# A hybrid decoder layer on eight cores: the merge gates as three fp32r products, with weights split on ScalarE and GpSimd

## The chip, the cores and the metric

The kernel runs on the 8 cores of one Trainium2 chip. The time is that of the device, in microseconds, from launch to end, of the slowest core. Each core has TensorE (PE, matmuls), VectorE (DVE), ScalarE (ACT), GpSimd (POOL), and SyncE (SP), which here only issues transfers.

## The reference

One layer over a sequence of 1024 tokens with 1024 channels. Cut to what matters here:

```python
hn = _rmsnorm(h, norm_g[l]) * (1.0 + scale[:, None, :]) + shift[:, None, :]
u = hn @ w_in[l]
(ar, ak, av, aw, aa, ag, bq, bf, bi, bg, cq, ck, cv, cg, dx, dg, mg) = jnp.split(u, split_at, -1)
ya = _rwkv7(...) * jax.nn.silu(ag)        # a recurrence with a state of 64x64 for each head
yb = _hgrn2(...) * jax.nn.silu(bg)
yc = _retention(...) * jax.nn.silu(cg)
yd = _rglru(...) * jax.nn.silu(dg)
merge_gates = jax.nn.sigmoid(mg.astype(jnp.float32).reshape(B, T, N_BRANCH, D_MODEL))
branches = (ya, yb, yc, yd)
merged = sum(merge_gates[:, :, b_i] * (branches[b_i] @ w_branch[l, b_i]) for b_i in range(N_BRANCH))
h = h + gate[:, None, :] * (merged @ w_out[l])
return _rmsnorm(h, final_g)
```

`mg` is 4096 columns wide: for each of four branches, a gate of 1024 columns. For 128 tokens the gates are 4 × 8 contraction tiles of 128 by 1024 columns.

## The kernel before

Each core computes 128 of the 1024 tokens, its own ones, the last of its window; the history of the window, up to 896 tokens, is recomputed on each core for the four recurrent branches. It has these stages.

1. The start (0 to 60 us): x is normalised and turned, the modulation vector is computed. The normalised input is kept in two halves, `hn_hi` and `hn_lo`, both of type fp32r, whose sum is the fp32 value; `hn_own` is that sum for the own tokens.
2. The bulk projections (26 to 227 us): 14 column tiles that need all 1024 tokens. Each is three fp32r products, high times high, high times low, low times high, with the weights split into a high half (a cast on GpSimd, `L530`) and a low half (a subtraction on GpSimd, `L532`); the first tiles are split on ScalarE and VectorE.
3. The RWKV recurrence, 8 chunks of 128 tokens on TensorE. A chunk begins with eight turns (`L993`) and the products of keys (`L1022`), then comes a solve in levels: TensorE, VectorE, TensorE, VectorE, with products of 32x32 (`L1044`, `L1058`, `L1067`, `L1076`) and 64x64, and with the state's updates between (`L1102`, `L1117`, `L1118`). Each product waits for VectorE's work on the one before.
4. The tail: output norms, branch outputs, `w_out`, residual, final norm.

What TensorE does between the steps of the recurrence is written out by hand as a generator, `background()`. It yields after each *unit*; its parts are named "early i" and "late i". `fill(n, part)` takes n units unless that part is over, and `finish(part)` takes all that is left of it. A chunk has `fill(3, "early i")` between its key products and the first solve step, then one unit at each wait of the solve. Other engines have their own orders by hand: `early(i)` and `late(i)` on ScalarE list the copies out of the PSUM banks in program order. ScalarE also makes, at each chunk's start, two *time-major copies*, of the turned products in banks 4 and 5 (`[waits a_tm1_done]`), which the first solve steps need.

The background of chunks 2 to 6 is mostly `merge_gate(b, k)`: two units, each one fp32 matmul of `hn_own` (128x128) with half a slab of weights (128x512) into a bank of its own. The 32 slabs of merge gates, 128x1024 of weights each, and the slabs of the other late projections come by `load_slabs` on SP into a ring of four places; a place is loaded again once `s_slab_used` says that TensorE is done with it. Beside these the background has: the turns of own channels, of branch values and keys (`turn_own`, `turn_values`, `turn_keys`, `L702`), the retention and hgrn states (`states`), the scores of both (`ret_scores`, hgrn scores in `L859`), head sums, and `branch(b)`, the branch's output product and, on VectorE, its addition to the merged sum. Gates are numbered 0 to 31 in order of execution (branches 3, 2, 1, 0). After eight gates ScalarE takes the sigmoid out of the banks into `merge_sig`; it needs a table load before it.

## Time and profile before

| | |
|---|---|
| median of 3 runs | 468.18 us (467.7 to 470.81) |
| profiled execution | 467.68 us |
| span of its slowest core, core 5 | 465.8 us |
| spans of the others | 458.8 to 463.9 us |

The profile page and the timelines are of core 5 unless a row says otherwise. A timeline row gives the start and the duration in us from the span's start, the engine, the line of the kernel, operation, output and input tiles, shapes, a count of merged instructions, and in brackets the idle time of the engine before it with what ended it. A matmul of fp32 is recorded as two instructions of the form, of fp32r as one. "PEclk" is the granted clock of TensorE as a share of full speed.

### The profile page before, as it was taken

The page shows a single profiled execution, that of the slowest core. Times are in us where ns is not written, and L with a number is a line of the kernel's source. Part 1 is how long each engine was busy: PE and PEld are TensorE (multiplying, and loading weights), DVE is VectorE, ACT ScalarE, POOL GpSimd, SP SyncE. Part 2 cuts the span into 40 slices and gives each one's busy share as a digit, 9 for nine tenths or more (in the row PEclk, how much of TensorE's full clock was granted, in tenths as well). Part 3 has the DMA queues.
Part 4 walks back from the last instruction along what each step waited for, and adds up shares of the span by engine and source line. Part 5 has one row for each costly group of instructions (what it writes and reads, how often), then busy time and mean ns, then how long its engine had stood idle before and what let it go on. Part 6 is the DMA issues. An engine that isn't in the chain of part 4 may idle for free.

```text
span 465.8 us, 11630 instructions; the slowest of 8 cores (458.8 to 465.8 us)
## 1 busy us (share of the span) xinstructions
PE 436.8 (94%) x5066; PEld 296.5 (64%) x5066; DVE 302.3 (65%) x606; ACT 166.7 (36%) x294; POOL 58.5 (13%) x46
## 2 busy tenths in 40 slices
PE   5997999999999999989999889999999999989884
PEld 5885787888577578867655465555755555545444
DVE  1779792899997996964385553556367364576834
ACT  5733456211713646441305104163161260501212
POOL 0000020077232154611000000000000000000000
PEclk9999799999999999999999979999999999997999
DMA  8998940011105011160157956555155545486221
GB/s 231 303 295 225 300 121 23 1 46 45 46 23 134 25 25 43 47 182 3 29 134 168 287 178 191 179 185 178 48 165 148 145 118 158 138 267 234 90 91 45
DMA packets 37747, 61.64 MB, mean 132 GB/s; under 512 B 3520, under 2 KB 26304, under 8 KB 37696
## 3 DMA queue, kind: packets, MB, share of 16 engines
q1 hardware_dynamic: 36112, 55.59, 40.6%
q10 hardware_dynamic: 1584, 5.31, 3.6%
q8 instruction: 40, 0.66, 0.6%
q14 instruction: 11, 0.09, 0.1%
HBM read 60.36 MB, written 0.52 MB: 131 GB/s over the span
## 4 chain that ended last, share of the span: by engine, by line
PE 80%; ACT 7%; DVE 7%; DMA 3%; issue 2%; SPq 0%; DVEq 0%; ACTq 0%
PE bank L555 23%; PE bank L788 12%; PE bank L803 3%; PE bank L1210 3%; PE bank L1058 3%; PE bank L601 2%; PE bank L1044 2%; PE bank L605 2%; PE bank L610 2%; DMA merged<-in_w_mod 2%; PE bank L702 2%; PE bank L717 2%; PE bank L684 1%; DVE slots L1577 1%; DMA slots<-in_x 1%
## 5 line engine op out<-in xcount | busy, mean ns | idle before, releaser
L788 PE MATMUL bank<-slots,hn_own 128*128 128x512 f32 x128 | 69.6, 637 | 1.3 <-ACT merge_sig L1358 1.3
L555 PE MATMUL bank<-hn_hi,w_hi 128*128 128x512 f32 x160 | 65.8, 412 | 0.0
L555 PE MATMUL bank<-hn_hi,w_lo 128*128 128x512 f32 x160 | 63.3, 396 | 0.0
L555 PE MATMUL bank<-hn_lo,w_hi 128*128 128x512 f32 x160 | 63.2, 395 | 0.0
L530 POOL CAST w_hi<-w_raw 128x512 fp32r<-128x512 f32 x20 | 19.5, 974 | 153.1 <-PE bank L555 87.9
L1307 ACT ACTIVATE slots<-bank 128x512 f32<-128x512 f32 x20 | 12.0, 599 | 68.1 <-PE bank L555 68.1
L555 PEld LDWEIGHTS bank<-hn_hi,w_hi 128*128 128x128 f32 x160 | 30.1, 188 | 8.5 <-issue 1.5
L532 POOL TENSOR_TENSOR w_lo<-w_raw,w_hi 128x512 fp32r<-128x512 f32 x20 | 35.0, 1748 | 1.6
L555 PEld LDWEIGHTS bank<-hn_hi,w_lo 128*128 128x128 f32 x160 | 30.1, 188 | 7.3
L555 PEld LDWEIGHTS bank<-hn_lo,w_hi 128*128 128x128 f32 x160 | 30.1, 188 | 7.2 <-issue 0.7
L1514 ACT ACTIVATE slots<-stage,tab 128x128 f32<-128x128 f32 x16 | 5.6, 394 | 75.3 <-DVE stage L2107 75.3
L1358 ACT ACTIVATE slots<-bank 128x256 f32<-128x256 f32 (+2 forms) x38 | 12.1, 344 | 49.1 <-PE bank L1079 21.7
L2106 DVE TENSOR_TENSOR stage<-stage,bank 128x128 f32<-128x128 f32 x32 | 9.2, 287 | 27.3 <-PE bank L1058 26.7
L1058 PEld LDWEIGHTS bank<-stage 32*32 32x32 f32 x1024 | 11.1, 107 | 24.0 <-DVE stage L2097 15.5
L1044 PEld LDWEIGHTS bank<-stage 32*32 32x32 f32 x1024 | 11.0, 107 | 24.0 <-DVE stage L2107 11.5
L788 PEld LDWEIGHTS bank<-slots,hn_own 128*128 128x128 f32 x128 | 20.2, 190 | 9.2 <-issue 5.0
L2097 DVE TENSOR_TENSOR stage<-bank,tab 128x128 f32<-128x128 f32 x32 | 9.3, 291 | 22.5 <-PE bank L1044 22.0
L2078 DVE TENSOR_TENSOR stage<-bank,tab 128x128 f32<-128x128 f32 x16 | 4.7, 292 | 25.0 <-PE bank L1022 24.7
L1577 DVE SCALAR_TENSOR_TENSOR slots<-slots,small 128x512 f32<-128x512 f32 x25 | 19.2, 769 | 0.8
L624 PE MATMUL bank<-tab 128*128 128x128 f32 x110 | 16.3, 304 | 3.2 <-DMA tab<-in_tables 3.2
L1264 ACT ACTIVATE stage<-x_turned,small 128x512 f32<-128x512 f32 x15 | 12.1, 805 | 19.0 <-DVE small L1590 19.0
L601 PE MATMUL bank<-hn_hi,w_hi 128*128 128x512 f32 x56 | 17.1, 423 | 1.4 <-ACT hn_hi L1269 0.7
(314 smaller groups left out, 845.5 us busy)
## 6 DMA issues: line engine op xcount, KB each, us to landing
slots<-in_w_in SPq DMA_DIRECT2D x32, 512.0 KB, 4.1
slots<-in_w_mod SPq DMA_DIRECT2D x32, 256.0 KB, 5.6
w_raw<-in_w_in SPq DMA_DIRECT2D x20, 256.0 KB, 3.4
slots<-in_x SPq DMA_DIRECT2D x9, 512.0 KB, 8.9
slots<-in_w_branch SPq DMA_DIRECT2D x8, 512.0 KB, 4.7
slots<-in_w_out SPq DMA_DIRECT2D x8, 512.0 KB, 6.7
slots<-in_w_in SPq DMA_DIRECT2D x24, 128.0 KB, 5.7
w_raw<-in_w_in SPq DMA_DIRECT2D x4, 512.0 KB, 8.5
```

Source lines behind the costliest of these rows:

```text
L530: nc.gpsimd.tensor_copy(w_hi[p][:, :, :], w_raw[p][:, :, :]).then_inc(s_pool_step, 1)
L532: nc.gpsimd.tensor_tensor(w_lo[p][:, :, :], w_raw[p][:, :, :], w_hi[p][:, :, :].bitcast(F32), ALU.subtract).then_inc(s_w_lo_ready, 1)
L555: last = mm(bank[banks[n]][:, :], w[p][:, k4, :], h[:, k, n * HALF:(n + 1) * HALF], start=(p == 0 and k4 == 0 and q == 0), stop=(p == 1 an ...
L601: mm(bank[b][:, :], w4_hi[q][:, kk, b % 4 * P:(b % 4 + 1) * P], hn_hi[:, k, h], start=(k == 0), stop=False)
L624: mm(bank[6][:, 0:P], ident, ident, start=True, stop=True)
L788: last = mm(bank[n][:, :], hn_own[:, k, 1:], w[:, n * HALF:(n + 1) * HALF], start=(k == 0), stop=(k == KT - 1))
L803: last = mm(bank[banks[n]][:, :], y_all[:, b, k, :], w[:, n * HALF:(n + 1) * HALF], start=(k == 0), stop=(k == 1))
L1044: last = mm(bank[5][r, 32 * h:32 * h + 32], m13(h)[r, c0:c0 + 32], Td[r, h, :], start=True, stop=True, tile_position=(32 * q, 32 * q))
L1058: last = mm(bank[6][r, 32 * h:32 * h + 32], v_lev[r, h, :], Ud[r, h, :], start=True, stop=True, tile_position=(32 * q, 32 * q))
L1210: last = mm(o, merged_ch[:, k, :], w[:, cs], start=(k == 0), stop=(k == KT - 1))
L1264: nc.scalar.activation(hn_f32[z % 4], x_turned[:, k, halves(n)], ACT.Identity, scale=gs[:, k:k + 1], bias=sh[:, k:k + 1]).then_inc(s_hn_a_ ...
L1577: nc.vector.scalar_tensor_tensor(out=acc[q], in0=w_mod[k], scalar=cond[:, k:k + 1], in1=acc[q], op0=MUL, op1=ADD).then_inc(s_mod_acc, 1)
```

## The change

It changes how merge gates are computed, and what stands around them.

- `merge_gate` makes three fp32r products for a unit instead of one fp32 product: own high half with W's high, own high with W's low, own low with W's high. The high half of W is cast by ScalarE, one 128x1024 slab at a time (`cast_to(count)` does the casts up to a number), into three places in turn; the cast of gate z waits for its slab and for gate z − 3 to be used. GpSimd then subtracts it from the slab, in place, for the low half, and TensorE waits for that (`s_w_lo_ready`). The own tokens' halves are copied beside each other, high on ScalarE, low on GpSimd (`own_hi`, `own_lo`).
- Slabs 4 to 9 get six more places, in rows of `hn_lo` that are free once the bulk projections are done (`AHEAD`).
- The background is cut anew: gates 2 to 11 move by one or so, the turns of branch b's second values stand before chunk 4's start, the units between the hgrn scores are no gates any more (they come in chunk 6), and all of two branch products stand in the last part.
- ScalarE's `early` and `late` have `cast_to` calls among the copies.
- At the start, four warming products less ahead of `modulation(0)`, and two operations of VectorE ahead of `gains(0)`.
- `merge_sig` of branch 1, the hgrn leftovers and the small weights `wa2` and `lru_w` lie in other places.

```diff
-        sig = [over(f"merge_sig{i}", (2, 3, 17, 18)[i]) for i in range(4)]
+        sig = [over(f"merge_sig{i}", (2, 3, 10, 18)[i]) for i in range(4)]
+        own_hi, own_lo = hn_hi[:, KT - 1, :], hn_lo[:, KT - 1, :]
...
             def load_slabs(first, last):
                 for g in range(first, last):
-                    if g >= len(RING):
-                        sp.wait_ge(s_slab_used, g - len(RING) + 1)
+                    if g == len(RING):
+                        sp.wait_ge(s_hn_own_ready, 2)
+                    if free_after[g] is not None:
+                        sp.wait_ge(s_slab_used, free_after[g] + 1)
...
+            pool.wait_ge(s_proj_done, 2 * len(BULK))
+            nc.gpsimd.tensor_copy(own_lo[:, 0:HIST].rearrange("p (k t) -> p k t", t=P), hn_lo[:, 0:KT - 1, OWN])\
+                .then_inc(s_hn_own_ready, 1)
+            for z in range(GATES):
+                pool.wait_ge(s_w4_hi_ready, W4_HI + z + 1)
+                g = gate_slab(z)
+                nc.gpsimd.tensor_tensor(gate_lo[slab_place[g]], slab(g), gate_hi[z % len(gate_hi)].bitcast(F32),
+                                        ALU.subtract).then_inc(s_w_lo_ready, 1)
...
-            for k in (3, 4):
-                pe.wait_ge(s_mod_acc, k)
-                warm(4)
+            pe.wait_ge(s_mod_acc, 3)
+            warm(3)
+            pe.wait_ge(s_mod_acc, 4)
+            warm(1)
             modulation(0)
...
+                ks = slice(k * P, (k + 1) * P)
+                hi, lo = gate_hi[z % len(gate_hi)], gate_lo[slab_place[gate_slab(z)]]
+                pe.wait_ge(s_w_lo_ready, W_LO + z + 1)
                 for n in range(2):
-                    last = mm(bank[n][:, :], hn_own[:, k, 1:], w[:, n * HALF:(n + 1) * HALF], start=(k == 0),
-                              stop=(k == KT - 1))
+                    c = slice(n * HALF, (n + 1) * HALF)
+                    mm(bank[n][:, :], own_hi[:, ks], hi[:, c], start=(k == 0), stop=False)
+                    mm(bank[n][:, :], own_hi[:, ks], lo[:, c], start=False, stop=False)
+                    last = mm(bank[n][:, :], own_lo[:, ks], hi[:, c], start=False, stop=(k == KT - 1))
...
+            def cast_to(count):
+
+                while cast["z"] < count:
+                    z = cast["z"]
+                    g = gate_slab(z)
+                    act.wait_ge(s_place_landed[slab_place[g]], slab_count[g])
+                    if z >= len(gate_hi):
+                        act.wait_ge(s_slab_used, gate_slab(z - len(gate_hi)) + 1)
+                    elif z == 2:
+                        act.wait_ge(s_slab_used, AR_SLAB + 2)
+                    nc.scalar.activation(gate_hi[z % len(gate_hi)], slab(g), ACT.Copy).then_inc(s_w4_hi_ready, 1)
+                    cast["z"] += 1
...
             def late(i):
...
                 if i == 3:
                     turned(v_b, 0, s_bi_turned, s_bi_tm_ready)
                     merge_sigmoids(0)
+                    cast_to(11)
                     load_gate_rows(6)
                 if i == 4:
                     act.wait_ge(s_b_d_ready, 1)
                     copy(dz, dz, s_b_e_ready, ACT.Exp)
+                    cast_to(17)
...
                 if i == 6:
                     head_root(1, ret_root, bank[2][:, 256:512], "eps")
                     head_root(2, hgrn_root, bank[3][:, 256:512], "eps")
+                    cast_to(30)
```

Three places of the two orders follow. On ScalarE, from the end of chunk 3 to chunk 4's time-major copies (`stage` out of banks 4 and 5), before:

```order
L1358 ACT_TABLE_LOAD
L1358 ACTIVATE merge_sig0_64<-bank0 128x512 [waits slab_used]
L1358 ACTIVATE merge_sig0_64<-bank1 128x512
L1408 DMA slots<-in_w_mod 128x1024 [waits gate_acc]
L1408 DMA merged_69<-in_w_mod 128x1024 [waits gate_acc]
L1358 ACTIVATE stage<-bank4 128x512 [waits a_tm1_done]
L1358 ACTIVATE stage<-bank5 128x512 [waits a_tm2_done]
L1358 ACTIVATE hgrn_v_72<-bank2 128x4x128 [waits bi_turned]
L1358 ACTIVATE hgrn_v_72<-bank3 128x4x128 [waits bi_turned]
```

and now, where `gate_hi` are the high halves:

```order
L1398 ACT_TABLE_LOAD
L1398 ACTIVATE merge_sig0_64<-bank0 128x512 [waits slab_used]
L1398 ACTIVATE merge_sig0_64<-bank1 128x512
L1486 ACTIVATE gate_hi2_89<-slots 128x1024 [waits slab_used,slab_landed0]
L1486 ACTIVATE gate_hi0_87<-slots 128x1024 [waits slab_used,slab_landed1]
L1486 ACTIVATE gate_hi1_88<-slots 128x1024 [waits slab_used,slab_landed2]
L1448 DMA slots<-in_w_mod 128x1024 [waits gate_acc]
L1448 DMA merged_69<-in_w_mod 128x1024 [waits gate_acc]
L1398 ACTIVATE stage<-bank4 128x512 [waits a_tm1_done]
L1398 ACTIVATE stage<-bank5 128x512 [waits a_tm2_done]
L1398 ACTIVATE hgrn_v_72<-bank2 128x4x128 [waits bi_turned]
L1398 ACTIVATE hgrn_v_72<-bank3 128x4x128 [waits bi_turned]
```

Three casts stand between the sigmoids and the time-major copies, and so ahead of the values' copies that follow.

On TensorE, the start of chunk 4, before, from the last turn of the chunk (`L993`) to the first solve step (`L1044`):

```order
L993 MATMUL bank<-tab,slots 128x128 [waits a_ends_ready,a_u_ready,a_w_ready]
L993 MATMUL bank<-tab,slots 128x128
L993 MATMUL bank<-tab,stage 128x128 x6
L1022 MATMUL bank<-stage 64x64 x16
L702 MATMUL bank<-tab,slots 128x128 [waits bi_tm_ready]
L702 MATMUL bank<-tab,slots 128x128 x7
L788 MATMUL bank<-slots,hn_own 128x512 [waits slab_landed2,sig_ready]
L788 MATMUL bank<-slots,hn_own 128x512
L702 MATMUL bank<-tab,slots 128x128 [waits bi_tm_ready]
L702 MATMUL bank<-tab,slots 128x128 x6
L788 MATMUL bank<-slots,hn_own 128x512 [waits slab_landed3]
L1044 MATMUL bank<-stage 32x32 [waits a_x_ready,a_tm_ready]
```

and now, from the key products (`L1062`) to the third unit, behind which the first solve step comes (`L737` is the line of the background's turns, `L830` to `L832` are one unit):

```order
L1062 MATMUL bank<-stage 64x64 x16
L737 MATMUL bank<-tab,slots 128x128 [waits bi_tm_ready]
L737 MATMUL bank<-tab,slots 128x128 x6
L830 MATMUL bank<-gate_hi_89,hn_hi 128x512 [waits w_lo_ready,sig_ready]
L831 MATMUL bank<-gate_lo_83,hn_hi 128x512
L832 MATMUL bank<-gate_hi_89,hn_lo 128x512
L830 MATMUL bank<-gate_hi_89,hn_hi 128x512
L831 MATMUL bank<-gate_lo_83,hn_hi 128x512
L832 MATMUL bank<-gate_hi_89,hn_lo 128x512
L737 MATMUL bank<-tab,slots 128x128 [waits ke_ready,kz_tm_ready]
L737 MATMUL bank<-tab,slots 128x128 x6
L830 MATMUL bank<-gate_hi_87,hn_hi 128x512 [waits w_lo_ready]
```

The turn of branch b's second values has left this place for the end of chunk 3; the keys' turn has come ahead of the gate's two units, another turn of keys ahead of the third unit, and each gate waits for its low half.

On ScalarE, the start of chunk 5, from the Exp of 128x2048 to the copies of banks 4 and 5, before:

```order
L1358 ACTIVATE slots<-slots 128x2048 [waits b_d_ready]
L1358 ACTIVATE turned_odd_71<-bank4 128x512 [waits a_tm1_done]
L1358 ACTIVATE turned_odd_71<-bank5 128x512 [waits a_tm2_done]
L1358 ACT_TABLE_LOAD
L1358 ACTIVATE merge_sig1_65<-bank0 128x512 [waits slab_used]
L1358 ACTIVATE merge_sig1_65<-bank1 128x512
```

and now:

```order
L1398 ACTIVATE slots<-slots 128x2048 [waits b_d_ready]
L1486 ACTIVATE gate_hi2_89<-slots 128x1024 [waits slab_used,slab_landed2]
L1486 ACTIVATE gate_hi0_87<-slots 128x1024 [waits slab_used,slab_landed3]
L1486 ACTIVATE gate_hi1_88<-slots 128x1024 [waits slab_used,slab_landed0]
L1398 ACTIVATE turned_odd_71<-bank4 128x512 [waits a_tm1_done]
L1398 ACTIVATE turned_odd_71<-bank5 128x512 [waits a_tm2_done]
L1398 ACT_TABLE_LOAD
L1398 ACTIVATE merge_sig1_65<-bank0 128x512 [waits slab_used]
L1398 ACTIVATE merge_sig1_65<-bank1 128x512
```

Again three casts stand ahead of the time-major copies, behind the Exp.

## Rows read from the trace of the kernel before

**Rows 1.** The cores: us from first to last instruction, mean granted TensorE clock.

```profile
core 0: 462.5 us, clock 0.982
...
core 4: 458.8 us, clock 0.998
core 5: 465.8 us, clock 0.977
```

**Rows 2.** The page, the chain that ended last, by engine.

```profile
PE 80%; ACT 7%; DVE 7%; DMA 3%; issue 2%; SPq 0%; DVEq 0%; ACTq 0%
```

**Rows 3.** The page's costliest groups: the merge gates.

```profile
L788 PE MATMUL bank<-slots,hn_own 128*128 128x512 f32 x128 | 69.6, 637 | 1.3 <-ACT merge_sig L1358 1.3
```

**Rows 4.** Timeline of TensorE, chunk 5: start, us, engine, line, operation.

```profile
357.10 1.13 PE L788 MATMUL bank<-slots,hn_own 128*128 128x512 f32 x2
358.16 0.45 PE L1058 MATMUL bank<-stage 32*32 32x32 f32 x32
```

**Rows 5.** Timeline of TensorE, last bulk tiles, fp32r products between solve steps.

```profile
201.51 0.50 PE L555 MATMUL bank<-hn_hi,w_hi 128*128 128x512 f32 x1
201.84 0.40 PE L555 MATMUL bank<-hn_lo,w_hi 128*128 128x512 f32 x1
...
203.11 0.45 PE L1058 MATMUL bank<-stage 32*32 32x32 f32 x32
```

**Rows 6.** Timelines of ScalarE and of TensorE, start of chunk 5.

```profile
340.59 1.90 ACT L1358 ACTIVATE slots<-slots 128x2048 f32<-128x2048 f32 x1
...
342.75 2.84 PE L788 MATMUL bank<-slots,hn_own 128*128 128x512 f32 x6
345.53 0.45 PE L1044 MATMUL bank<-stage 32*32 32x32 f32 x32
```

**Rows 7.** Timelines of TensorE near 270, core 5 first, then core 4.

```profile
271.88 0.49 PE L737 MATMUL bank<-hn_own,slots 128*128 128x129 f32 x2 [1.72 <-issue]
...
269.97 0.49 PE L737 MATMUL bank<-hn_own,slots 128*128 128x129 f32 x2 [1.20 <-issue]
```

**Rows 8.** Windows, core 5: busy us of the engines, PEclk, DMA share, GB/s.

```profile
274.00:277.00 3.00, 3.00 (x41) 2.71 (x40) 1.53 (x3) 0.27 (x1) 0.00 (x0) 0.50 0.39 147
```

**Rows 9.** Timeline of VectorE, the modulation at the start.

```profile
30.98 0.16 DVE L1585 SCALAR_TENSOR_TENSOR small<-bank,par 128x2 f32<-128x2 f32 x1 [1.78 <-PE bank L590]
```

**Rows 10.** Groups by line, engine and shape: ScalarE's cast of 128x1024.

```profile
L1257 ACT ACTIVATE w_hi<-w_raw 128x1024 fp32r<-128x1024 f32 x3 | 3.1, 1042 | 0.0
```

**Rows 11.** Timelines of GpSimd and VectorE, the splitting of bulk weights.

```profile
212.40 1.28 POOL L532 TENSOR_TENSOR w_lo<-w_raw,w_hi 128x512 fp32r<-128x512 f32 x1
...
93.57 2.15 POOL L532 TENSOR_TENSOR w_lo<-w_raw,w_hi 128x512 fp32r<-128x512 f32 x1
...
94.61 2.19 DVE L1713 SCALAR_TENSOR_TENSOR slots<-slots,par 128x1024 f32<-128x1024 f32 x1
```

**Rows 12.** Timelines of ScalarE and of TensorE, start of chunk 3.

```profile
285.80 1.11 ACT L1358 ACTIVATE own_channels<-bank 128x256 f32<-128x256 f32 x4
...
288.41 0.45 PE L1044 MATMUL bank<-stage 32*32 32x32 f32 x32
```

**Rows 13.** Timelines of ScalarE and of TensorE, start of chunk 4.

```profile
312.55 1.09 ACT L1358 ACTIVATE stage<-bank 128x512 f32<-128x512 f32 x2
...
314.68 0.98 PE L702 MATMUL bank<-tab,slots 128*128 128x128 f32 x7
```

**Rows 14.** Timelines of ScalarE and of TensorE, start of chunk 7.

```profile
401.29 1.08 ACT L1358 ACTIVATE turned_odd<-bank 128x512 f32<-128x512 f32 x2
...
404.97 0.45 PE L1044 MATMUL bank<-stage 32*32 32x32 f32 x32 [0.40 <-DVE stage L2087]
```

**Rows 15.** Timelines of TensorE and of VectorE, hgrn scores, start of chunk 6.

```profile
370.61 3.70 PE L788 MATMUL bank<-slots,hn_own 128*128 128x512 f32 x8
374.25 0.41 PE L993 MATMUL bank<-tab,slots 128*128 128x128 f32 x2
...
373.21 0.82 DVE L1953 TENSOR_REDUCE hgrn_fin<-hgrn_own 128x64 f32<-128x384 f32 x1
```

110 lines of the change are left out of this document (73 added, 37 removed).

## The prediction

> **What bounds the kernel now.** I read the spans of the cores first: the profiled execution took 467.68 us, of which its slowest core, 5, spans 465.8 [rows 1]; the median of the three runs, 468.18, is 0.1% above, and I work against 467.7. The chain that ended last, on the page, is TensorE for 80% of the span, ScalarE and VectorE for 7% each, transfers for 3% [rows 2]. So what is taken off TensorE counts, and a wait of TensorE counts in full. The recurrence is a chain TensorE, VectorE, TensorE; the background units fill its gaps, so a cheaper unit shortens each step only as long as it is ready when its turn comes. Then the chunk starts were read, engine by engine: what ScalarE does there, and when TensorE's first solve step of the chunk begins.
>
> **What the change removes.** *Merge gates.* A unit (one contraction tile on one half of 512 columns) was one fp32 product: there are 64, recorded as 128 matmuls, busy 69.6 us [rows 3]. Alone between two steps a unit takes 358.16 − 357.10 = 1.06 us [rows 4]. Six fp32r products of the same shape, two units' worth, take 203.11 − 201.51 = 1.60 [rows 5]: 0.33 to the second, as much after the last, and about 0.24 for each between. Three alone so give 0.33 + 0.24 + 0.33 = 0.90, three more in a row 0.71; in fp32, three units in a row take 345.53 − 342.75 = 2.78 [rows 6], so 0.86 for each after the first. Either way a unit saves about 0.165: 64 × 0.165 = **−10.6** (bounds 64 × 0.16 = 10.2, and 16.6 if every unit went at 0.80). *Slabs ahead.* Near 271 TensorE stands still for 1.72 us with the next slab of weights due and nothing else that the trace shows; with six more places filled early I take that gap and some 1.5 us of short DMA waits as gone: **−3.2** (bounds 0, if the gap isn't a slab's, and 3.2) [rows 7]. *Clock.* Right behind that gap core 5 runs at the lower level, granted 0.50, so 1.2 GHz [rows 8]; core 4, with 1.20 us idle at the same instruction [rows 7], has a mean of 0.998 over its whole span [rows 1]. Core 0 is 3.3 us shorter than core 5 [rows 1], and core 5's low stretch is its main difference: **−3.0** (bounds 0 and 3.5). *Start.* Four warming products fewer ahead of the modulation product that VectorE waits for (1.78 us) [rows 9], and the work put ahead of the gains lies beside: **−0.5** (bounds 1.8 either way, the length of that wait). Sum: **−17.3**.
>
> **What it adds.** Each gate's slab is now cast on ScalarE, 128x1024: 1.04 us, 32 of them [rows 10]. Then GpSimd subtracts. The trace has that operation at half the size only: 1.28 us alone, 2.15 us when it meets VectorE [rows 11]. For 128x1024 I take twice the first, 2.6 us, since the recurrence's own VectorE operations are short and mostly read PSUM; the bound above is 4.3. The lag from a cast's start to its gate is so 3.6 us. Two facts make it cost. ScalarE works in program order, so a cast that is queued ahead of a copy holds that copy. And `fill(3)` at a chunk's start puts three units ahead of the solve's first step, so a unit that waits for its low half holds the recurrence itself; behind it everything on TensorE is queued. Before, these units waited for nothing. So, start by start, the new time of the first step against the old one:
>
> - Chunk 3 [rows 12]. The own copies begin at 285.80, now about 1.3 later (cast 2 stands ahead of the time-major copies), last 1.11, then cast 3 (1.04) and its low half (2.6), then a unit (0.85): 292.7. The old step began at 288.41 with two units fewer done, 1.95: 290.35. **+2.35**.
> - Chunk 4 [rows 13]. The merge gate copies are followed by three casts, then the time-major copies, then the second copy of the turned values (again 1.09); the turn of the keys waits for these: 312.55 + 3 × 1.04 + 1.09 + 1.09 = 317.8. The same turn began before at 314.68, with two units more done (1.96): 312.7. **+5.1**.
> - Chunk 5 [rows 6]. Casts 14 and 15 can't begin before the Exp of 1.90 us ends at 342.4; the third unit needs low half 15: 342.4 + 1.04 + 2 × 2.6 + 0.85 = 349.5 against 345.53. **+3.95**.
> - Chunk 7 [rows 14]. The same, behind the copies of the norm roots, after which the time-major copies began at 401.29: 401.3 + 1.04 + 5.2 + 0.85 = 408.4 against 404.97. **+3.4**.
>
> Together 14.8 (bounds 0, if lows and copies are all ready in time, and 14.8 + 5 × 1.7 = 23.3 at 4.3 us for each of the five low halves in it). Where a low half sets the pace, some 12 units save nothing: +2.0 taken back. Later units of chunks 5 and 6 wait for GpSimd now and then: a gate's two units with a step behind each take 2 × (0.90 + 0.45) = 2.7 us [rows 4, 5], just more than 2.6, so **+1.2** (bounds 0 and, at 4.3 for some 12 gates, 17).
>
> *Cover lost in the hgrn scores.* Two gate units between the score products and four behind them hid VectorE's reduction, which ends at 373.21 + 0.82 = 374.03; the next chunk starts at 374.25 [rows 15]. All six go into chunk 6. Without the first two (1.06 each) the scores finish 2.1 us earlier and the reduction with them; the six units take 2.1 + 3.7 = 5.8 us, now in another place. TensorE is idle instead for about 3.7 us. **+3.7** (bounds 0, if they fill gaps in chunk 6, and 5.8).
>
> *Tail.* All eight units of two branches run in the last part, before some stood ahead of it; VectorE's adding comes later, and the output weights are asked for ahead of branch slabs. I take one and a half units of 1.06: **+1.5** (bounds 0 and 3). The copies of the two 128x896 halves lie beside projection products and cost nothing; if their cover were gone, they cost one more ScalarE copy of about 1.04 us [rows 10].
>
> Costs: 14.8 + 2.0 + 1.2 + 3.7 + 1.5 = 23.2. Net 467.7 − 17.3 + 23.2 = **473.6**.
>
> *Clock again.* Core 5's stretch at 0.50 stands right behind a TensorE gap of 1.72 us [rows 7, 8]. The change makes four gaps of that size or larger. Each may bring a stretch like the one that I took as 3.0 us; core 4, which went through a gap of 1.20 untouched, says that not each gap does. I take half of 4 × 3.0: **+6.0** (bounds 0 and 12). Forecast **479.5 us**.
>
> **A rule against the change.** The half-size subtraction took 1.28 us in one place and 2.15 in another, and a VectorE operation with two SBUF inputs that ran beside the second took 2.19 [rows 11]. The Trainium skill, page GPSIMD Engine Reference, section on key points, says that GpSimd's SBUF interfaces are shared with VectorE, with contention when a VectorE instruction has two SBUF inputs; the trace agrees in these rows. As a mechanism here: low halves that meet the two-input operations of a chunk start or a modulation row take 4.3 us instead of 2.6; the sum above has 2.6, and with 4.3 in the five that the chunk starts wait for it would be 8.5 us more. That is the third rival.
>
> **The rivals.**
> 1. *The stalls without the clock.* The waits come, TensorE's clock holds: 473.6, so 468 to 474. For it: core 4's gap. 0.17.
> 2. *The gain wins (the other side).* The waits at the four chunk starts are covered: ScalarE and GpSimd come to a start with the first casts done, because TensorE's background before it is what is late. Then the gates save 10.6 and the gap and its clock 6.2, and what stays of the 23.2 is 8 to 12: 457 to 462. The place is the copy and cast order on ScalarE at chunks 4 and 5; it decides below 17.3 us of new waits in all. Against it: the Exp's end at 342.4 and the merge gate copies fix those casts, and both follow from TensorE's own last gate. 0.16.
> 3. *GpSimd sets the pace.* Low halves at 4.3 us: five in the chunk starts cost 8.5 more, 488; units between may wait too, up to 17 more, or all four clock stretches come, 6 more: 486 to 497. For it: the rows above; against: VectorE's operations in the solve mostly read PSUM and one SBUF input where rows 11 show two from SBUF. 0.12.
> 4. *Nothing much changes.* The lags hide half, the cover lost in the scores is won back in chunk 6: 464 to 468. That is also where it ends if the slabs ahead bring nothing and only chunk 4's wait comes (467.7 − 11.1 + 5.1 + 2.0 + 3.7 = 467.4). 0.08.
>
> **How the numbers follow.** The forecast case, stalls and part of the clock, 475 to 485, has 0.47. The range should leave out 0.2: the case of the gain (0.16) and the upper third of the third rival (0.04) stay outside: 463 to 490. The likeliest case's own range is 475 to 485. One per cent of 468.18 is 4.7 us, about what a measurement of this kernel can tell from no change: faster means below 463.5, slower above 472.9. Faster: rival 2, 0.16. Same: rival 4 and the lower part of rival 1 (0.10), 0.18. Slower: the rest, 0.66.
>
> **What the profile of the changed kernel would show.** The gates as 192 products with about 0.90 us from a lone unit's first product to the next step; if it is above 1.0 the 10.6 is wrong. No gap of 1.7 near 271 and no 0.50 behind it. At each chunk start TensorE idle for 2 to 5 us, with GpSimd's subtraction or ScalarE's copy as what ended it; if these gaps are under 1 us, rival 2 holds. GpSimd's 128x1024 subtraction at 2.6; at 4 it is rival 3. Between the score products and chunk 6 about 3 us idle for VectorE. The granted clock at 0.50 behind two or so of the gaps. What would make the forecast wrong most easily is the state in which ScalarE reaches a chunk start: I took it from the old order, and a TensorE that is ahead or behind by 3 us there makes or removes a wait.

## The result and the profile after

The changed kernel took 520.87 us (median; 517.0 to 528.09) against 468.43 before, a ratio of 1.108 (95% interval 1.100 to 1.116): 52 us slower where 11 were forecast, and outside the range of 463 to 490. Some executions fall in a slower state, in which cores of one die show a lower clock; the medians here are over all executions, the ratios compare those outside that state. The profiled execution of the changed kernel took 519.89 us, and its slowest core, 4, spans 517.9 with a granted clock of 0.905; before, core 5 had 0.977 [rows 1].

The page after: busy times first, then the chain that ended last, by engine, then three groups of instructions (busy us, mean ns, idle before).

```profile
PE 450.1 (87%) x5122; PEld 323.8 (63%) x5122; DVE 337.8 (65%) x606; ACT 199.3 (38%) x327; POOL 136.0 (26%) x79
...
PE 65%; DVE 14%; ACT 6%; DMA 5%; SPq 3%; issue 3%; POOL 2%; ACTq 0%; DVEq 0%
...
L571 POOL TENSOR_TENSOR gate_lo<-slots,gate_hi 128x1024 fp32r<-128x1024 f32 x32 | 76.9, 2421 | 142.1 <-ACT gate_hi L1486 142.0
...
L830 PE MATMUL bank<-gate_hi,hn_hi 128*128 128x512 f32 x64 | 36.7, 574 | 10.5 <-POOL gate_lo L571 9.5
L1486 ACT ACTIVATE gate_hi<-slots 128x1024 fp32r<-128x1024 f32 x32 | 32.7, 1056 | 23.2 <-PE bank L832 16.5
```

TensorE was 80% of the chain [rows 2] and is 65%. VectorE had 7% and has 14%; it is busy for 337.8 us with the same 606 instructions that took 302.3 before. GpSimd's 128x1024 subtraction takes 2.42 us, the cast on ScalarE 1.06.

The units of the gates do what they should. A timeline of TensorE in chunk 4, at full clock (start, us, line):

```profile
347.04 0.50 PE L830 MATMUL bank<-gate_hi,hn_hi 128*128 128x512 f32 x1
347.38 0.39 PE L831 MATMUL bank<-gate_lo,hn_hi 128*128 128x512 f32 x1
347.61 0.40 PE L832 MATMUL bank<-gate_hi,hn_lo 128*128 128x512 f32 x1
347.93 0.45 PE L1098 MATMUL bank<-stage 32*32 32x32 f32 x32
```

347.93 − 347.04 = 0.89 us for a lone unit, where fp32 took 1.06 [rows 4].

The new waits at chunk starts, one row each for chunks 3, 4, 5 and 7, with the idle time in brackets:

```profile
289.62 0.50 PE L830 MATMUL bank<-gate_hi,hn_hi 128*128 128x512 f32 x1 [2.71 <-POOL gate_lo L571]
...
323.54 1.26 PE L737 MATMUL bank<-tab,slots 128*128 128x128 f32 x7 [4.59 <-ACT hgrn_v L1398]
...
359.04 0.79 PE L830 MATMUL bank<-gate_hi,hn_hi 128*128 128x512 f32 x1 [3.35 <-POOL gate_lo L571]
...
435.95 0.50 PE L830 MATMUL bank<-gate_hi,hn_hi 128*128 128x512 f32 x1 [3.21 <-POOL gate_lo L571]
```

2.71 + 4.59 + 3.35 + 3.21 = 13.9 us. At chunk 4 the engine waited for is ScalarE, at the others GpSimd. Those are the starts of [rows 12, 13, 6 and 14]. From a chunk's first turn to its first solve step it is 9.85, 11.56, 8.94 and 9.41 us in chunks 3, 4, 5 and 7 (median of the cores), where it was 6.36, 6.69, 4.36 and 5.25: 17.1 us more in all.

Another wait of TensorE is new, at the start of chunk 6, for VectorE's reduction of the hgrn scores. It is 3.5 us here and in every run with the new background; this is its row in the kernel with fp32 gates (e1, below):

```profile
375.86 0.66 PE L1026 MATMUL bank<-tab,slots 128*128 128x128 f32 x2 [3.52 <-DVE hgrn_fin L2019]
```

And one that was not there before, inside the solve of chunk 5. First TensorE, then VectorE, then GpSimd:

```profile
375.64 0.65 PE L1084 MATMUL bank<-stage 32*32 32x32 f32 x32 [4.65 <-DVE stage L2180]
```

```profile
367.92 0.29 DVE L2170 TENSOR_TENSOR stage<-bank,tab 128x128 f32<-128x128 f32 x1 [0.19 <-PE bank L1084]
368.24 1.88 DVE L2011 TENSOR_TENSOR slots<-slots 128x128 f32<-128x128 f32 x1
370.04 2.45 DVE L2012 TENSOR_TENSOR slots<-slots,own_channels 128x128 f32<-128x128 f32 x1
372.41 2.42 DVE L2011 TENSOR_TENSOR slots<-slots 128x128 f32<-128x128 f32 x1
...
374.96 0.27 DVE L2179 TENSOR_TENSOR stage<-stage,bank 128x128 f32<-128x128 f32 x1
```

```profile
367.46 7.23 POOL L571 TENSOR_TENSOR gate_lo<-slots,gate_hi 128x1024 fp32r<-128x1024 f32 x3 [3.76 <-ACT gate_hi L1486]
```

GpSimd makes three low halves without a pause from 367.46 to 374.7. VectorE's three additions and products in that time have 128x128 elements and both inputs in SBUF (`slots<-slots`, `slots<-slots,own_channels`). They take 0.28 us each just before; now 1.88, 2.45 and 2.42, one behind each subtraction. The solve's step on VectorE (L2179, 0.27 us, at 374.96) is queued behind them, and TensorE waits 4.65 us for it.

To see which part of the program grew, I took the start of each chunk's first turn (`L993`, now `L1033`) in all eight cores and the differences between them. Median of the cores, in us; "low" is twice the missing clock times the span, so the us that TensorE's clock was at its lower level, 1.2 GHz:

```
                      to 0    0     1     2     3     4     5     6    7+tail  low
before               194.1  33.0  24.5  26.6  27.7  31.4  33.0  25.5   65.7    18
after                192.8  33.0  27.1  25.2  31.8  38.1  42.9  29.9   86.5    78
fp32 gates (e1)      192.7  33.0  27.1  25.5  27.7  31.7  34.7  27.5   83.1    44
no split (e2)        193.6  33.0  26.9  24.8  26.3  31.3  30.0  25.3   82.0    41
high only (e3)       193.0  33.0  27.9  24.8  26.8  35.2  32.2  26.1   82.7    55
unused low (e14)     192.3  33.0  27.7  25.2  29.0  37.4  42.7  29.0   89.9    75
four pieces (e15)    192.8  33.1  25.6  25.0  31.7  34.9  42.2  26.5   87.0    67
fp32, branch 1st(e9) 192.8  33.0  26.6  25.5  27.7  31.7  34.2  27.4   76.9    35
casts behind (e12)   192.9  33.0  26.7  23.9  24.9  29.2  32.9  33.3   63.0    44
one ahead (e17)      192.8  33.0  26.7  23.9  25.0  29.1  33.1  25.0   65.3    27
```

Chunks 3 to 6 grew by 25 us, and the part from chunk 7 on by 21.

### The profile page after: what moved, and what is told of

Same layout as the page of the kernel before. It is cut to its first block, busy times and chain, and to the rows that moved or that the text cites. A ratio compares the mean times of both kernels' runs of the same rounds, so it can differ in the third digit from the quotient of the medians.

```text
span 517.9 us, 11840 instructions; the slowest of 8 cores (503.2 to 517.9 us)
## 1 busy us (share of the span) xinstructions
PE 450.1 (87%) x5122; PEld 323.8 (63%) x5122; DVE 337.8 (65%) x606; ACT 199.3 (38%) x327; POOL 136.0 (26%) x79
## 4 chain that ended last, share of the span: by engine, by line
PE 65%; DVE 14%; ACT 6%; DMA 5%; SPq 3%; issue 3%; POOL 2%; ACTq 0%; DVEq 0%
PE bank L589 21%; PE bank L830 4%; PE bank L1250 3%; DMA slots<-in_w_mod 2%; DMA slots<-in_w_branch 2%; PE bank L831 2%; POOL gate_lo L571 2%; PE bank L832 2%; PE bank L635 2%; PE bank L1084 2%; PE bank L639 2%; PE bank L644 2%; DVE slots L2071 2%; PE bank L1098 2%; PE bank L752 2%
## 5 line engine op out<-in xcount | busy, mean ns | idle before, releaser
L571 POOL TENSOR_TENSOR gate_lo<-slots,gate_hi 128x1024 fp32r<-128x1024 f32 x32 | 76.9, 2421 | 142.1 <-ACT gate_hi L1486 142.0
L589 PE MATMUL bank<-hn_hi,w_hi 128*128 128x512 f32 x160 | 65.8, 412 | 0.0
L830 PE MATMUL bank<-gate_hi,hn_hi 128*128 128x512 f32 x64 | 36.7, 574 | 10.5 <-POOL gate_lo L571 9.5
L1486 ACT ACTIVATE gate_hi<-slots 128x1024 fp32r<-128x1024 f32 x32 | 32.7, 1056 | 23.2 <-PE bank L832 16.5
L831 PE MATMUL bank<-gate_lo,hn_hi 128*128 128x512 f32 x64 | 29.7, 464 | 0.0
L832 PE MATMUL bank<-gate_hi,hn_lo 128*128 128x512 f32 x64 | 29.4, 460 | 0.0
L1084 PEld LDWEIGHTS bank<-stage 32*32 32x32 f32 x1024 | 12.3, 116 | 27.4 <-DVE stage L2180 13.8
L2170 DVE TENSOR_TENSOR stage<-bank,tab 128x128 f32<-128x128 f32 x32 | 9.3, 290 | 25.3 <-PE bank L1084 25.0
L2179 DVE TENSOR_TENSOR stage<-stage,bank 128x128 f32<-128x128 f32 x32 | 9.2, 287 | 25.2 <-PE bank L1098 24.7
L1084 PE MATMUL bank<-stage 32*32 32x32 f32 x1024 | 15.9, 203 | 10.4 <-DVE stage L2180 7.1
L830 PEld LDWEIGHTS bank<-gate_hi,hn_hi 128*128 128x128 f32 x64 | 14.0, 219 | 16.3 <-POOL gate_lo L571 11.5
L1098 PEld LDWEIGHTS bank<-stage 32*32 32x32 f32 x1024 | 12.2, 116 | 18.7 <-DVE stage L2170 9.7
## 6 DMA issues: line engine op xcount, KB each, us to landing
slots<-in_x SPq DMA_DIRECT2D x9, 512.0 KB, 10.6
```

The costliest lines, as they stand in the source:

```text
L571: nc.gpsimd.tensor_tensor(gate_lo[slab_place[g]], slab(g), gate_hi[z % len(gate_hi)].bitcast(F32), ALU.subtract).then_inc(s_w_lo_ready, 1)
L589: last = mm(bank[banks[n]][:, :], w[p][:, k4, :], h[:, k, n * HALF:(n + 1) * HALF], start=(p == 0 and k4 == 0 and q == 0), stop=(p == 1 an ...
L830: mm(bank[n][:, :], own_hi[:, ks], hi[:, c], start=(k == 0), stop=False)
L831: mm(bank[n][:, :], own_hi[:, ks], lo[:, c], start=False, stop=False)
L832: last = mm(bank[n][:, :], own_lo[:, ks], hi[:, c], start=False, stop=(k == KT - 1))
L1084: last = mm(bank[5][r, 32 * h:32 * h + 32], m13(h)[r, c0:c0 + 32], Td[r, h, :], start=True, stop=True, tile_position=(32 * q, 32 * q))
```

## The experiments

All ratios are to the kernel before, run on the same chip, with a 95% interval.

**Fp32 gates in the new frame (e1).** Casts and subtraction out, one fp32 product for a unit, all else as changed.

```diff
-                pe.wait_ge(s_w_lo_ready, W_LO + z + 1)
+                w = use_slab(gate_slab(z))
...
+                    last = mm(bank[n][:, :], hn_own[:, k, 1:], w[:, c], start=(k == 0), stop=(k == KT - 1))
```

> The changed kernel with its new background, its earlier slabs, its start and its places, but each unit of a merge gate again one fp32 product on the slab as it landed: no cast on ScalarE, no subtraction on GpSimd. The own halves are still copied. Theory A (the splitting of the weights costs the time, by waits at the chunk starts, by VectorE's operations that run beside GpSimd, and by the lower clock behind the gaps): 465 to 475, near the kernel before. Theory B (the new cut of the background and the later end of it cost most, the last part with its wait for branch slabs above all, 21 us longer): 485 or more.

490.94 us, ratio 1.043 (1.038 to 1.048). Between the theories: the new frame alone (all of the change but the cheaper products and the splitting) costs 4.3%, 20 us, and 17 of them lie in the last part (83.1 against 65.7); the splitting has the rest. Chunk 3 is as before. TensorE's idle time from 227 us on (mean of the cores, gaps over 0.1 us, by what ended them) went from 0.3 to 6.3 us for transfers, from 3.6 to 9.2 for VectorE, from 3.2 to 4.5 for ScalarE and from 3.7 to 6.3 under "issue".

**No split (e2).** Three products, but three casts in all and no subtraction.

```diff
-                while cast["z"] < count:
+                while cast["z"] < min(count, len(gate_hi)):
...
-                pe.wait_ge(s_w_lo_ready, W_LO + z + 1)
+                pe.wait_ge(s_w4_hi_ready, W4_HI + min(z, 2) + 1)
+                use_slab(gate_slab(z))
+                lo = hi
```

> The changed kernel with three fp32r products in each unit, but only the first three high halves are ever cast; every later gate reads one of these three in all its products and waits only for its own slab to land, and GpSimd subtracts nothing. So the gates' values are left out after the third, the transfers stay. It differs from the kernel with fp32 gates by the products alone. Theory A: 10 us under that one (64 units at 0.165), so 455 to 465, if TensorE is what bounds the recurrence. If the units' price is not on the path: the same time. Theory B: 475 or more, as the last part is unchanged.

480.89 us, ratio 1.019 (1.003 to 1.035): 2.4% under e1, 11 us, the price that was forecast for the products alone. The interval is wide, but the times that the two ratios use lie apart on the same chip, 489.4 to 491.7 and 476.6 to 482.8 us. The absolute time is above the 455 to 465 of theory A, as theory B had it: the last part stayed.

**High half only (e3).** All casts, no subtraction.

```diff
-            for z in range(GATES):
-                pool.wait_ge(s_w4_hi_ready, W4_HI + z + 1)
-                g = gate_slab(z)
-                nc.gpsimd.tensor_tensor(gate_lo[slab_place[g]], slab(g), gate_hi[z % len(gate_hi)].bitcast(F32),
-                                        ALU.subtract).then_inc(s_w_lo_ready, 1)
...
-                pe.wait_ge(s_w_lo_ready, W_LO + z + 1)
+                pe.wait_ge(s_w4_hi_ready, W4_HI + z + 1)
+                lo = hi
```

> The changed kernel with all 32 casts on ScalarE where they are, but no subtraction on GpSimd: the low half is left out, its product reads the high half. Theory A1 (GpSimd is most of it: its 2.4 us behind each cast, and VectorE's two-input operations beside it): 480 to 490, some 30 to 40 under the changed kernel. Theory A2 (the casts ahead of ScalarE's copies are most of it): 505 to 515. Theory B: little under the changed kernel as well, and the same last part.

486.83 us, ratio 1.033 (1.028 to 1.038). The casts cost 1.4% over e2, 7 us, nearly all at chunks 4 and 5 (31.3 to 35.2, 30.0 to 32.2). The subtraction costs the difference to the changed kernel, 1.108 − 1.033 = 7.5%, **35 us**.

**Low product last (e4).**

```diff
-                pe.wait_ge(s_w_lo_ready, W_LO + z + 1)
+                pe.wait_ge(s_w4_hi_ready, W4_HI + z + 1)
...
-                    mm(bank[n][:, :], own_hi[:, ks], lo[:, c], start=False, stop=False)
-                    last = mm(bank[n][:, :], own_lo[:, ks], hi[:, c], start=False, stop=(k == KT - 1))
+                    mm(bank[n][:, :], own_lo[:, ks], hi[:, c], start=False, stop=False)
+                    if n == 0:
+                        pe.wait_ge(s_w_lo_ready, W_LO + z + 1)
+                    last = mm(bank[n][:, :], own_hi[:, ks], lo[:, c], start=False, stop=(k == KT - 1))
```

> The changed kernel with the same three products for a unit, but the order high by high, own low by high, own high by low; TensorE waits for the cast ahead of the first and for the low half only ahead of the third. It shortens each wait for GpSimd by at most two products, 0.5 us at full clock. Theory A with the gaps as such: 2 to 5 us under the changed kernel. If the clock's fall behind a gap counts more than the gap: the gaps of 3 us stay nearly as long, so no change, 516 to 522.

520.84 us, ratio 1.095 (1.082 to 1.107). The interval overlaps that of the changed kernel; it says little.

**Branch slabs first, first try (e5).**

```diff
-            load_slabs(MG_SLAB[MERGE_ORDER[1], 0], BR_SLAB[MERGE_ORDER[2], 0])
+            load_slabs(MG_SLAB[MERGE_ORDER[1], 0], OUT_SLAB)
```

> The changed kernel with one thing moved on SyncE's queue: the four slabs of the last two branches are asked for ahead of x, the final gains and four slabs of the output weights, not behind them. In the kernel with fp32 gates TensorE waited for such a slab from 425.9 to 438.9, and from there to the end of its recurrence its clock was at the lower level; that part was 83 us where the kernel before has 66. Theory: the order on the queue, with gates that end later, is what costs there; 8 to 15 us under the changed kernel, with the wait gone and the clock at its higher level up to the last norms. Rival: the slabs wait for places in the ring, not for their turn on the queue; then within 3 us of the changed kernel.

519.1 us, ratio 1.109 (1.102 to 1.115). This edit did nothing: the bound that I gave the first call of `load_slabs`, `OUT_SLAB`, is four under the index of the first output slab, so the last four branch slabs still stood behind. The trace shows the queue as it was. It counts as a second measurement of the changed kernel, and neither for nor against the theory; e9 and e10 make the move.

**Filler in the gaps (e6).**

```diff
+                if z in (3, 15, 28):
+                    for _ in range(3):
+                        mm(bank[0][0:64, :], ident[64:128, 0:64], tab[64:128, 512:1024], start=False, stop=False)
```

> The changed kernel with three products of zeros (64x64 by 512, added into the open bank of gates 3, 15 and 28) ahead of the wait for the low half at the starts of chunks 3, 5 and 7, where TensorE stood idle for 2.7 to 3.4 us. They give no result and take time that was idle. Theory (idle TensorE takes the clock down to its lower level, and this costs beside the gap): chunk 3 goes from 32 to 28 or 29 us, chunks 5 and 7 gain 3 us each, the whole 5 to 10 us under the changed kernel. Rival (the clock falls for another reason, or such small products don't hold it): the same time, or up to 3 us more.

527.56 us, ratio 1.128 (1.122 to 1.135), slower. The filler lay in a gap at chunk 3 only. At chunks 5 and 7 the wait stands ahead of the first unit, and the filler stood behind it, ahead of the third; chunk 5 in core 4:

```profile
357.13 0.80 PE L833 MATMUL bank<-gate_hi,hn_hi 128*128 128x512 f32 x1 [3.34 <-POOL gate_lo L571]
...
359.99 5.38 PE L829 MATMUL bank<-tab 64*64 64x512 f32 x6
```

The gap stayed and 5.38 us came on top, at the lower clock, and as much in chunk 7 (3.19 and 5.38). So the slower time is no sign against the theory. At chunk 3 the gap was filled, the first solve step came 0.7 us sooner and the products right behind ran at full clock in core 4; but the clock fell 13 us later (at 301.7), the low time of the chunk is the same 6.8 us (median of the cores), and the chunk went from 31.8 to 35.0. In this one place the filler moved the low stretch and didn't remove it. More the run can't tell.

**Low products behind the gate's others (e7).**

```diff
+                pe.wait_ge(s_w_lo_ready, W_LO + z + 1)
+                for n in range(2):
+                    last = mm(bank[n][:, :], own_hi[:, ks], lo[:, c], start=False, stop=(k == KT - 1))
```

> The changed kernel with the low half's products of both units put behind the second unit's others, and the wait for GpSimd with them. So GpSimd does all its subtractions, at the same places of its queue, but TensorE waits for one some 2 us later and no longer ahead of a chunk's first solve step. Theory L (the lag behind the cast is the main cost of the subtraction's 34 us): 20 us or more under the changed kernel, 485 to 500. Theory C (VectorE's operations beside GpSimd's are the main cost; VectorE is busy for 338 us, without the subtraction for 301): the lag saves 10 at most, 508 to 518, and VectorE stays above 330.

515.91 us, ratio 1.103 (1.097 to 1.108), VectorE busy for 337.9 us. All of TensorE's waits for GpSimd shrank from 9.5 to 3.2 us in the slowest core, and the time hardly moved: theory C. In the mean of the cores, from 227 us on, they went from 9.7 to 3.2, and its waits for VectorE from 19.0 to 25.4: the wait only changed its name.

**Subtractions that nobody reads (e14).** This one tells the two theories apart.

```diff
-                pe.wait_ge(s_w_lo_ready, W_LO + z + 1)
+                pe.wait_ge(s_w4_hi_ready, W4_HI + z + 1)
+                lo = hi
...
+                        act.wait_ge(s_w_lo_ready, W_LO + z - len(gate_hi) + 1)
...
+                        if free_after[g] in gate_of:
+                            sp.wait_ge(s_w_lo_ready, W_LO + gate_of[free_after[g]] + 1)
```

> The kernel with the high half alone (ratio 1.033), and GpSimd makes all 32 low halves as in the changed kernel, but no product reads them and TensorE never waits for one; only a slab's next transfer and the cast after next wait for the subtraction too. The third product reads the high half. Theory C (GpSimd's subtractions hold VectorE's operations with two SBUF inputs, and these hold the solve): VectorE busy above 330 us and ratio 1.085 to 1.105, almost the whole of the changed kernel's time without a single wait of TensorE for GpSimd. Theory L (what costs is TensorE's wait for the low half): ratio 1.03 to 1.045.

514.82 us, ratio 1.097 (1.090 to 1.105). It differs from e3 only in what GpSimd does and in what waits for it: no product reads a low half, but the slab's next transfer and the cast after next wait for the subtraction. 6.4%, 30 us. What TensorE waited for in the slowest core, in total, times and longest; in e3 the same two come to 0.4 us and to nothing:

```profile
PE bank L1089 <- DVE stage L2186: 7.9, 4, 5.4
PE bank L1089 <- DVE stage L2166: 6.9, 3, 4.2
```

In the mean of the cores, from 227 us on, TensorE's idle time for VectorE went from 8.9 us (e3) to 27.9; for ScalarE it went from 10.7 to 9.7 and for transfers from 6.6 to 5.9, so the held casts and slabs are not what costs. TensorE is busy for 9 us more (433.2 to 442.3, median of the cores), with 75 us at the lower clock and not 55. The 19 and the 9 are nearly all of the 30. Groups of VectorE by line; three lines each of the solve's start and of its levels, in the kernel before, then here:

```profile
L2082 DVE TENSOR_TENSOR stage<-stage 128x128 f32<-128x128 f32 x8 | 2.8, 350 | 0.4
...
L2083 DVE TENSOR_TENSOR stage<-stage,tab 128x128 f32<-128x128 f32 x8 | 2.3, 292 | 0.3
...
L2097 DVE TENSOR_TENSOR stage<-bank,tab 128x128 f32<-128x128 f32 x32 | 9.3, 291 | 22.5 <-PE bank L1044 22.0
```

```profile
L2161 DVE TENSOR_TENSOR stage<-stage 128x128 f32<-128x128 f32 x8 | 7.9, 991 | 0.4
...
L2162 DVE TENSOR_TENSOR stage<-stage,tab 128x128 f32<-128x128 f32 x8 | 10.6, 1319 | 0.3
...
L2176 DVE TENSOR_TENSOR stage<-bank,tab 128x128 f32<-128x128 f32 x32 | 9.3, 290 | 21.1 <-PE bank L1089 20.6
```

The first two have both inputs in SBUF (`stage<-stage`, `stage<-stage,tab`): 350 and 292 ns before, 991 and 1319 now. The third, of the same size, has one input in PSUM (`stage<-bank,tab`): 291 and 290. The first two stand between the key products and the first solve step of each chunk. In all eight cores, from 250 us on, 136 of 376 VectorE operations of 128x128 with two SBUF inputs meet a subtraction: they take 1.74 us in the mean and up to 2.49, the others 0.29. Those with an input in PSUM take 0.29 whether they meet one (154) or not (350).

**The subtraction in four pieces (e15).**

```diff
+                for q in range(4):
+                    cs = slice(q * 256, (q + 1) * 256)
+                    last = nc.gpsimd.tensor_tensor(gate_lo[slab_place[g]][:, cs], slab(g)[:, cs],
+                                                   gate_hi[z % len(gate_hi)][:, cs].bitcast(F32), ALU.subtract)
+                last.then_inc(s_w_lo_ready, 1)
```

> The changed kernel with each subtraction of 128x1024 on GpSimd as four of 128x256. If an operation of VectorE with two SBUF inputs waits for the instruction that GpSimd is at, it now waits for a quarter of it: the two operations at a chunk's start go from 1.1 to 1.7 us mean to 0.5 to 0.9, the solve's stalls shrink, 10 to 20 us under the changed kernel. If the two share by time and not by instruction, or if GpSimd's queue goes first every time: as the changed kernel, or slower by what 96 more starts cost.

506.46 us, ratio 1.083 (1.079 to 1.087): 14 us less than the changed kernel. The same three groups of VectorE, and GpSimd's:

```profile
L2158 DVE TENSOR_TENSOR stage<-stage 128x128 f32<-128x128 f32 x8 | 4.4, 546 | 0.4
...
L2159 DVE TENSOR_TENSOR stage<-stage,tab 128x128 f32<-128x128 f32 x8 | 4.0, 496 | 0.3
...
L2173 DVE TENSOR_TENSOR stage<-bank,tab 128x128 f32<-128x128 f32 x32 | 9.2, 289 | 36.1 <-PE bank L1087 35.7
```

```profile
L573 POOL TENSOR_TENSOR gate_lo<-slots,gate_hi 128x256 fp32r<-128x256 f32 x128 | 96.9, 796 | 109.1 <-ACT gate_hi L1489 109.1
```

With 0.80 us for a piece, an operation that took 1.32 us takes 0.50, and none that meets a piece takes over 0.86. So VectorE waits for the instruction that GpSimd is at, though GpSimd now works 96.9 us and not 76.9.

**Branch slabs first, really (e9, e10).**

```diff
-            load_slabs(MG_SLAB[MERGE_ORDER[1], 0], BR_SLAB[MERGE_ORDER[2], 0])
+            load_slabs(MG_SLAB[MERGE_ORDER[1], 0], OUT_SLAB + len(OUT_PLACES))
```

> The run before with this name in mind (the changed kernel, branch slabs first) moved no row of SyncE's queue: x, the gains and the output weights still stood ahead of the last four branch slabs. Here they really stand behind, in the kernel with fp32 gates, which has no casts and no subtraction and was 4.3% over the kernel before, 17 us of it in the part from chunk 7 on. Theory (the order on the queue and the transfers ahead of the slab make the wait of 13 us, and the wait takes the clock down): that part goes from 83 to 70 or less, ratio 1.00 to 1.02. Rival (places in the ring are what the slabs wait for, or the clock stays down for other reasons): 80 or more, ratio 1.035 to 1.045.

> The same move in the changed kernel itself, with casts and subtractions. If the last part has the same cause there: 10 to 15 us less than the changed kernel, ratio 1.075 to 1.09; the rest, chunks 3 to 6, as in the changed kernel.

e9: 482.07 us, ratio 1.028 (1.023 to 1.033), the last part 76.9 for 83.1. e10: 510.29 us, ratio 1.085 (1.075 to 1.095), 80.8 for 86.5. SyncE's queue and the chain of e1, without the move; a row of SP gives when the transfers are issued:

```profile
423.72 2.12 SPq L535 DMA_DIRECT2D slots<-in_w_out  x4
425.88 6.08 SPq L520 DMA_DIRECT2D slots<-in_w_branch  x4
```

```profile
425.88 12.98 DMA slots<-in_w_branch
```

```profile
439.00 2.05 PE L839 MATMUL bank<-slots,y_all 128*128 128x512 f32 x2 [6.78 <-DMA slots<-in_w_branch]
```

The slab was asked for at 425.88, behind 2 MB of output weights, and landed 12.98 us later. TensorE's branch product, 1.06 us a pair before, is 2.05 here, at the lower clock. The move takes 6 of the 17 us. The other 11 go with the new cut of the background (e11 has the part at 64.8); how much of them is units, how much waits and how much the clock wasn't taken apart. The low time in this part is 8.5 us before, 27 in e1 and 19 in e9 (median of the cores).

**Two products (e8), the old end (e11), casts behind (e12), sigmoids first (e13), one cast ahead (e17).** W's low half is left out in these, so gate weights are rounded to fp32r. The cuts of the later ones are shown against the one before, and in part.

```diff
-                    mm(bank[n][:, :], own_hi[:, ks], lo[:, c], start=False, stop=False)
```

> A version that may beat both kernels: a unit is two fp32r products, own high by high and own low by high; W's low half is left out, so the weights of the merge gates are rounded to fp32r. No subtraction on GpSimd, the casts as they are, and the branch slabs first on SyncE's queue. From the kernel with the high half alone (ratio 1.033) the third products go, 64 at 0.23 us, some 12 us where TensorE bounds, and the last part gets shorter by 10 or more: 455 to 465, ratio 0.97 to 0.99. If the casts bound it instead: 470 to 475.

481.11 us, ratio 1.026 (1.020 to 1.033). The move of branch slabs in it was again the one that moves nothing.

```diff
-                yield from merge_gates(19, 21)
+                yield from merge_gates(20, 24)
...
-                yield from merge_gates(27, 32)
+                yield from merge_gates(30, 32)
```

> Two products for a unit, W's low half left out (gate weights rounded to fp32r), and from chunk 5 on the background of the kernel before: gates between the hgrn scores again, two and a half branch products ahead of the last part. ScalarE's casts follow that order. The run with two products in the new background had ratio 1.026, with 80 to 86 us from chunk 7 on against 66 before. Theory (the new cut costs 17 us there and 3 in chunks 5 and 6): 455 to 465, ratio 0.97 to 0.99. If the casts take back what the cut gives: 468 to 475.

470.97 us, ratio 1.004 (1.001 to 1.007). The last part is 64.8 us again, 17 less than in e8, which has the same casts in number: the later cut of the background had made it longer. But chunk 6 is 33.0, not 23.8 (e8), with 24 us at the lower clock and not 4, so that the whole gains 2.2%, 10 us.

```diff
                 if i == 3:
                     merge_sigmoids(0)
-                    cast_to(11)
...
                 if i == 4:
                     turned(v_b, 1, s_bi_turned, s_bi_tm_ready)
+                    cast_to(10)
```

> As the last one, but the casts at the chunk starts stand behind ScalarE's time-major copies: none ahead of them at chunk 4, one each at chunks 5 and 7. In the changed kernel and in all with casts TensorE stood still for 4.6 us at chunk 4, until the values' copies behind three casts. Theory (a cast ahead of a copy costs its 1.05 us where TensorE waits for the copy): chunk 4 gets 2 to 4 us shorter than in the last one, chunks 5 and 7 up to 1 us, ratio 0.01 lower, 450 to 462. If the gates' units then wait for their casts instead: the same as the last one.

469.33 us, ratio 0.995 (0.990 to 1.000). Chunk 4 went from 32.4 to 29.2.

```diff
                     cast_to(24)
                     hgrn_probs()
-                    cast_to(27)
```

> As the version with two products and casts behind, but casts 24 to 26 stand behind the sigmoids of branch 1 at chunk 6, not ahead of the time-major copies. There TensorE waited 3.57 us for the sigmoids, and its clock stayed at the lower level for most of the chunk in seven of eight cores: 33.3 us (0.63), in the eighth 25.1 us (0.92). Theory (the wait takes the clock down; the clock costs 8 us in that one chunk): chunk 6 at 24 to 26 us in all cores, the whole 455 to 463, ratio 0.97 to 0.985. Rival (the clock falls there whatever the wait): the same as that version, ratio 0.99 to 1.0.

468.89 us, ratio 1.004 (0.998 to 1.009). The wait had moved to cast 24, 3.08 us, and the clock was low again in four cores (0.63 or 0.64 over chunk 6).

```diff
                     cast_to(24)
                     hgrn_probs()
+                    cast_to(25)
...
                     merge_sigmoids(2)
+                    cast_to(27)
```

> Two products again, as the version with casts behind, and at chunk 6 one cast (24) ahead of the time-major copies, casts 25 and 26 behind the sigmoids. With three casts ahead TensorE waited 3.57 us for the sigmoids, with none 3.08 us for cast 24, and in both the clock was low over chunk 6 in most cores (33 us against 25 or 26). Theory (the gap takes the clock down): a gap of 1.5 us or less and chunk 6 at 25 us in all cores, ratio 0.975 to 0.985. Rival (the clock falls there anyway, by the light work of the hgrn scores ahead of it): chunk 6 stays at 33 us in most cores, ratio 0.99 to 1.0.

464.32 us, ratio 0.993 (0.990 to 0.997): under both kernels, by less than was forecast, and with rounded gate weights. Chunk 6 in cores 1 and 7 of this one execution (windows: us, PE busy and its count, the weight loads', VectorE's, ScalarE's and GpSimd's, the granted clock behind them), with the row of the wait ahead:

```profile
361.97:385.70 23.73, 21.86 (x481) 15.00 (x482) 13.64 (x40) 15.94 (x29) 0.00 (x0) 0.92 0.50 152
```

```profile
368.40:400.00 31.60, 29.93 (x481) 20.15 (x481) 13.68 (x40) 15.91 (x29) 0.00 (x0) 0.62 0.38 115
```

```profile
367.74 0.50 PE L825 MATMUL bank<-gate_hi,hn_hi 128*128 128x512 f32 x1 [1.52 <-ACT merge_sig L1395]
```

```profile
374.22 0.50 PE L825 MATMUL bank<-gate_hi,hn_hi 128*128 128x512 f32 x1 [1.67 <-ACT merge_sig L1395]
```

The same 481 matmuls, 23.73 us at 0.92 and 31.60 us at 0.62, behind gaps of 1.52 and 1.67. So the clock costs 7.9 us in one chunk, and gaps of nearly the same size don't decide it: neither theory holds as I wrote it.

**All three products with all that was found (e16).**

The edits of e7, e11, e12, e13 and e15 together.

> The changed kernel's three products with all that was found: the old end of the background, casts behind the copies and the sigmoids, the low products behind the second unit's others, subtraction in four pieces. Theory C: the contention stays in part, so 480 to 495, ratio 1.03 to 1.055, and still slower than the kernel before, since GpSimd works 75 us beside VectorE. If it comes under 468, the order of work was all that was wrong with three products.

492.44 us, ratio 1.055 (1.047 to 1.064). The order of work alone doesn't make three products pay: with nearly the same order and without low halves it is 1.004 (e13).

## Why the prediction was wrong

In the order of its steps.

- *Merge gates, −10.6.* Right: 0.89 us for a lone unit where 0.90 was taken, and 2.4% of 468, 11 us, between e1 and e2.
- *Slabs ahead and the clock behind that gap, −6.2.* Wrong, from its premise. The gap near 271 [rows 7] is not a slab's. In seven of the eight cores it stands ahead of the same instruction, with 4,241 of TensorE's matmuls and weight loads before it, lasts 1.1 to 2.0 us, and ends 2.2 to 2.5 us after a transfer of 16 KB on the queue of instructions (q8) starts. By this it is the next instructions that TensorE lacks. In the changed kernel this gap is gone and chunk 2 is 1.4 us shorter (26.6 to 25.2). But all eight cores now stand still in chunk 1, each behind the first 2,967, for 1.28 to 3.65 us, with the same 2.3 to 2.5 us behind a transfer of instructions. Core 4:

```profile
234.91 0.21 PE L1158 MATMUL bank<-stage 64*64 64x64 f32 x1 [1.28 <-issue]
```

  Chunk 1 is 2.6 us longer, and longer in the median of every run (25.3 to 28.0 for 24.5), so the gain was given back. In core 5 the transfers from 226 to 238 us take 0.76 of the DMA engines' time where they took 0.32; that the earlier slabs make the instructions late fits this, but wasn't tried. In e1 another such gap stands in chunk 5, behind the first 7,799, 3.75 to 4.31 us in every core.
- *Start, −0.5.* 194.1 to 192.8, so −1.3.
- *The four chunk starts, +14.8.* Right in place, three behind a low half and one behind casts, and near in size: 13.9 us of idle time, 17.1 us from first turns to first solve steps (a rough check, as units have moved). The low half took 2.42 us where I took 2.6, and the Exp of [rows 6] ends at 342.49 and not 342.4. But the waits for low halves can't be bought back one for one: in e14, without them, the four starts are still 12.0 us longer than before, as VectorE's two operations there are held.
- *Units that save nothing, +2.0, and later waits for GpSimd, +1.2.* The second came to 0.2 us: of 9.5 us of waits for low halves in core 4 the three chunk starts have 9.3. The first wasn't measured alone.
- *Cover lost in the hgrn scores, +3.7.* Right: TensorE waits 3.5 us for the reduction at chunk 6's start. That chunks 5 and 6 grow by 1.7 and 2.0 in e1, 3.7 together, is luck in part, as chunk 5 has the gap of instructions in it.
- *Tail, +1.5.* Failed, by 16 us. I counted the units that run later and left out what they free: a place in the ring comes free later, so the slab of the next branch is asked for behind the output weights. I had named that order on the queue and priced it with nothing; the trace of before has the rows to price it, with branch slabs and output weights on one queue and 4.7 and 6.7 us to land in the median. The order on the queue was the same before (output weights from 407.83, branch slabs from 411.87), but TensorE then waited 0.2 us at most for a branch slab, in the mean of the cores; now it waits 6.3 (e1).
- *The step that failed most: "the recurrence's own VectorE operations are short and mostly read PSUM", and the price of contention put on GpSimd.* I let the contention lengthen the subtraction, 2.6 to 4.3 us, as a rival with 0.12. The subtraction kept 2.42 us. What became longer is VectorE's operation, from 0.29 to 1.32 us in the mean for one line and from 0.35 to 0.99 for another, and where two of these stand in the chain at each chunk's start and ahead of solve steps as background, TensorE waits. e14 gives it alone: 30 us. The row to read was there, VectorE's 2.19 us beside GpSimd's 2.15 [rows 11]: both had become longer, and I followed only one. Two more rows of the kernel before, the same operation alone and the one ahead of the long one:

```profile
90.48 1.28 DVE L1713 SCALAR_TENSOR_TENSOR slots<-slots,par 128x1024 f32<-128x1024 f32 x1
...
93.25 1.32 DVE L1712 TENSOR_TENSOR slots<-slots 128x1023 f32<-128x1023 f32 x1
```

  GpSimd's 2.15 us end at 95.72, 1.15 behind the end of VectorE's operation at 94.57. VectorE's next, from 94.61, ends at 96.80, 1.08 behind GpSimd's. Each waited for the other in turn. So GpSimd's price grows with the length of VectorE's operation, which is 0.29 us in the solve, and VectorE's with the length of GpSimd's, 2.42. The Trainium skill, page SBUF — State Buffer, section on the two separate sides, calls the pair of ports that the two share an exclusive lock for a whole instruction; the rows of chunk 5 above and e15 agree, 0.50 us behind pieces of 0.80 where it was 1.32 behind 2.42.
- *Clock again, +6.* Too small. TensorE is at its lower level for 78 us and not for 18. In chunk 6 of e17, 31.60 us at 0.62 has 24 us of low clock, 23.73 at 0.92 has 4, and the first is 7.9 longer: 0.4 us for each us of low clock. By that estimate 60 us more of low clock are 24 us, part of the 30 and the 17 above and not beside them; the estimate rests on one pair of cores. What takes it down stays open: filler in one gap moved the low stretch and didn't remove it (e6), and gaps of 1.52 and 1.67 went both ways.

The parts, from differences of ratios along e1, e2, e3, e14 and the changed kernel: new frame +20 us, products −11, casts +7, subtractions that nobody reads +30, TensorE's waits for low halves +5 (1.108 − 1.097). They must add up to the whole, so that they do proves nothing. The last is not clear of noise, as the intervals (1.100 to 1.116 and 1.090 to 1.105) overlap. The 20 and the 30 are, and so are the signs of the 11 and the 7 by the times on their one chip (489.4 to 491.7 in e1, 476.6 to 482.8 in e2, 484.9 to 487.1 in e3).

## What to carry to other kernels

Before work goes to an idle GpSimd, list VectorE's operations with two SBUF inputs that stand in a chain, and charge each with up to one GpSimd instruction, not with its own length (136 of 376 met one here); if it must be, cut GpSimd's work into pieces. A unit that moves later moves the transfer that waits for its place: follow that transfer on its queue, past all that stands ahead of it. And split a merged change by parts: here the part that was wanted, cheaper products, was worth 11 us as forecast, and what came with it, the frame, the casts and the subtractions, took some 60.

## What the runs showed of the hardware

- A VectorE operation of 128x128 with both inputs in SBUF waits out a GpSimd instruction of two SBUF inputs: 1.88 to 2.45 us behind one of 2.42 where it takes 0.28. With one input in PSUM it keeps 0.29.
- GpSimd's subtraction costs 2.42 us at 128x1024 and 0.80 at 128x256, so four pieces 3.2.
- At three places (chunk 2 before, chunk 1 of the changed kernel, chunk 5 of e1) TensorE stood still for 1.1 to 4.3 us, each at the same instruction in seven or eight cores, until 2.2 to 2.5 us after a 16 KB transfer of instructions began; the profile has this time under "issue".
- The lower clock made 7.9 us in a stretch of 23.7, with the same program and the same execution, in another core.
